# The attention output product as three rounded products: its weights split into high and low parts on ScalarE and GpSimd

**Trace summary.** How to read it: one execution, slowest core, us unless ns; L and a number is a source line. 1 busy time by engine, 2 the same in 40 slices (tenths; PEclk the granted TensorE clock), 3 DMA queues, 4 the chain that set the end, 5 groups by cost and what they waited for, 6 DMA issues and landing times.

```text
span 1003.6 us, 14121 instructions
## 1 busy us (share of the span) xinstructions
PE 974.6 (97%) x5768; PEld 804.4 (80%) x5768; DVE 537.2 (54%) x730; ACT 454.3 (45%) x645; POOL 92.1 (9%) x75
## 2 busy tenths in 40 slices
PE   8999999899999999999999999999999999999998
PEld 8997649677788699975686777887999578999997
DVE  2105637543698452254563348986568536566554
ACT  3344314532576354333352337765487343433330
POOL 0380000000000045530000000000013000000000
PEclk9999999999999999999989999999999999999999
DMA  9900404977797466041169777964223706544531
GB/s 290 307 29 1 168 1 152 347 262 292 286 405 310 136 183 185 9 123 50 42 252 336 268 292 287 409 251 168 85 84 127 276 18 224 195 167 174 204 124 42
DMA packets 113400, 189.72 MB, mean 189 GB/s; under 512 B 24865, under 2 KB 55729, under 8 KB 113217
## 3 DMA queue, kind: packets, MB, share of 16 engines
q1 hardware_dynamic: 111552, 184.23, 50.9%
q0 software_dynamic: 1504, 2.73, 1.1%
q10 hardware_dynamic: 288, 1.98, 0.5%
HBM read 187.89 MB, written 1.05 MB: 188 GB/s over the span
## 4 chain that ended last, share of the span: by engine, by line
PE 86%; DMA 5%; DVE 3%; ACT 3%; issue 1%; SPq 1%; DVEq 0%; ACTq 0%
PE bank L1210 73%; DMA WE<-in_exp_w_gate_up 5%; PE bank L1251 2%; PE bank L1581 1%; PE bank L1611 1%; PE bank L1299 1%; DVE BL L1993 1%; PE bank L1595 1%; PE bank L1281 1%; ACT BH L894 1%; PE bank L1285 1%; PE bank L1264 1%; PE bank L1309 1%; ACT AC L863 0%; PE bank L1275 0%
## 5 line engine op out<-in xcount | busy, mean ns | idle before, releaser
L1993 DVE TENSOR_TENSOR BL<-WE,BH 128x2048 fp32r<-128x2048 f32 x72 | 164.3, 2289 | 42.9 <-ACT BH L894 42.2
L894 ACT CAST BH<-WE 128x2048 fp32r<-128x2048 f32 x72 | 137.2, 1908 | 41.1 <-PE bank L1210 23.9
L1210 PE MATMUL bank<-BH,XSA 128*128 128x512 f32 x256 | 82.0, 392 | 2.2 <-DVE BL L1993 2.2
L1210 PE MATMUL bank<-BH,XSB 128*128 128x512 f32 x256 | 81.7, 390 | 0.0
L742 POOL TENSOR_TENSOR QL<-WE,QH 128x2048 fp32r<-128x2048 f32 (+2 forms) x12 | 49.4, 4127 | 339.0 <-ACT QH L885 339.0
L1210 PE MATMUL bank<-WB,XT 128*128 128x512 f32 x160 | 70.4, 595 | 3.2 <-ACT XT L964 1.4
L1210 PE MATMUL bank<-XTH,WH 128*128 128x256 f32 x256 | 72.6, 284 | 0.8 <-DVE XTL L2147 0.8
L1210 PE MATMUL bank<-XTL,WH 128*128 128x256 f32 x256 | 72.4, 283 | 0.0
L1210 PE MATMUL bank<-XTH,WL 128*128 128x256 f32 x256 | 72.4, 283 | 0.0
L1210 PE MATMUL bank<-XTH,QH 128*128 128x256 f32 x224 | 64.0, 286 | 0.4 <-DVE XTL L1932 0.4
L1210 PE MATMUL bank<-XTH,QL 128*128 128x256 f32 x224 | 63.4, 283 | 0.0
(11 more groups left out here) (360 smaller groups left out, 2395.1 us busy)
## 6 DMA issues: line engine op xcount, KB each, us to landing
WE<-in_exp_w_gate_up SPq DMA_DIRECT2D x64, 1024.0 KB, 9.8
WE<-in_exp_w_down SPq DMA_DIRECT2D x32, 1024.0 KB, 7.4
WE<-in_w_up SPq DMA_DIRECT2D x16, 1024.0 KB, 5.1
WE<-in_w_down SPq DMA_DIRECT2D x16, 1024.0 KB, 5.6
WE<-in_w_in SPq DMA_DIRECT2D x7, 2048.0 KB, 8.3
WE<-in_w_in SPq DMA_DIRECT2D x8, 1024.0 KB, 8.5
WB<-in_w_out SPq DMA_DIRECT2D x2, 2560.0 KB, 9.5
WE<-in_w_in SPq DMA_DIRECT2D x12, 256.0 KB, 7.1
```

Source lines behind the costliest of these rows:

```text
L894: nc.scalar.copy(BH[pair_of(b)][:, :], raw[b % N_RAW]).then_inc(blk_high[pair_of(b)], 1)
L1210: ins = nc.tensor.matmul(dst, lhsT, rhs, start=first and n == 0, stop=last and n == len(pairs) - 1)
L1993: v.tensor_tensor(BL[pair_of(b)][:, :], raw[b % N_RAW], BH[pair_of(b)][:, :].bitcast(F32), ALU.subtract).then_inc(blk_low[pair_of(b)], 1)
```

**Timings so far.**

- median of three runs: 1005.87 us
- profiled execution: time, span: 1005.4 us, 1003.6 us
- busy: TensorE, VectorE, ScalarE, GpSimd: 97%, 54%, 45%, 9% of the span
- granted TensorE clock, mean: 0.993 of full speed
- ScalarE cast of 128x2048 to a high part (L894): 1908 ns
- VectorE low part of 128x2048 (L1993): 2289 ns
- VectorE scaling of 128x1024 in the layer norm (L1837, L1840): 1.28 us each
- last GpSimd low part of the first layer's projection ends: 68.3 us
- latent attention's probabilities (ScalarE, first layer): 113.36 to 118.63 us

**Reference program.**

```python
for l in range(2):
    (r_q, r_k, r_v, r_g, s_q, s_k, s_v, c_q, c_kv, k_rope) = jnp.split(x @ w_in[l], splits, axis=-1)
    ret_o = retention(rq, rk, r_v, r_g, ret_gn_w[l])              # 4 heads x 64, group norm, gate
    swa_o = sliding_window_sink_attention(...)                     # 6 heads x 64
    mla_o = latent_attention(...)                                  # 6 heads x 64
    mix = jnp.concatenate([ret_o, swa_o, mla_o], axis=-1) @ w_out[l]   # 256x1024 @ 1024x1024
    x = layer_norm(DEEPNORM_ALPHA * x + mix, ln1_g[l], ln1_b[l])
    x = layer_norm(DEEPNORM_ALPHA * x + grouped_moe(x, ...), ln2_g[l], ln2_b[l])
```

**Modification.**

`w_out` is loaded, in four pieces of two chunks, into the buffer `WE` that the projection's raw weights leave, as soon as their low parts are made; before, it went to `WB` after the latent values. ScalarE rounds each piece into `OUT_H` (in `WB`): three pieces ahead of the copies of the sliding window's probabilities, the fourth behind the sliding window's output. GpSimd subtracts and puts `OUT_L` in the place of the raw piece. ScalarE's copies of the heads' outputs from PSUM now round them (`ATT_H`), and a VectorE subtraction beside each gives `ATT_L` and frees the bank. Each matmul of `mix` becomes three. The square of the retention norm stands behind the third of six heads' exponentials of latent attention, its logarithm and root behind the fourth. Three one-input VectorE operations are replaced by two-input ones or merged.

```diff
+OUT_ORDER = (1, 2, 0, 3)
...
+        out_raw = WE[:, 0:KD * D]
+        OUT_H, OUT_L = over("OUT_H", "WB", 0, [P, KD, D]), over("OUT_L", "WE", 0, [P, KD, D])
+        ATT_H, ATT_L = over("ATT_H", "XT", 0, [P, KD, SEQ]), over("ATT_L", "WE", KD * D, [P, KD, SEQ])
...
-                sp.wait_ge(ret_roped, (l + 1) * 2)
-                sp.wait_ge(*full("mla_v1", l))
-                sp.dma_start(w_out[:, 0:C_MLA, :], wo[:, 0:C_MLA, :]).then_inc(wout_in, 16)
-                sp.dma_start(w_out[:, C_MLA:KD, :], wo[:, C_MLA:KD, :]).then_inc(wout2_in, 16)
+                for u in (7, 8, 9):
+                    sp.wait_ge(unit_low[u % 3], projected(l, u))
+                for c in OUT_ORDER:
+                    sp.dma_start(out_raw.rearrange("p (c n) -> p c n", c=KD)[:, 2 * c:2 * c + 2, :], wo[:, 2 * c:2 * c + 2, :]
+                                 ).then_inc(wout_in, 16)
...
+                for n, c in enumerate(OUT_ORDER):                       # GpSimd
+                    pool.wait_ge(out_high, l * 4 + n + 1)
+                    part = slice(2 * c, 2 * c + 2)
+                    nc.gpsimd.tensor_tensor(OUT_L[:, part, :], out_raw.rearrange("p (c n) -> p c n", c=KD)[:, part, :],
+                                            OUT_H[:, part, :].bitcast(F32), ALU.subtract).then_inc(out_low, 1)
...
+                act.wait_ge(ret_roped, (l + 1) * 2)                     # ScalarE
+                act.wait_ge(wout_in, (l + 1) * 4 * 16)
+                def high_out(c):
+                    part = slice(2 * c, 2 * c + 2)
+                    nc.scalar.copy(OUT_H[:, part, :], out_raw.rearrange("p (c n) -> p c n", c=KD)[:, part, :]).then_inc(out_high, 1)
+                for c in OUT_ORDER[:3]:
+                    high_out(c)
                 for h in range(0, 6, 2):
                     act.wait_ge(*full(f"swa_pT{h}", l))
                     nc.scalar.copy(swa_pT[:, h, :], bank(f"swa_pT{h}")[:, 0:3 * P]).then_inc(*took(f"swa_pT{h}"))
...
-                nc.scalar.copy(XT[:, 4, :], bank("swa_o1")[:, 0:SEQ]).then_inc(*took("swa_o1"))
-                softmax_exp("mla", l, mla_p1, mla_p0, DQ ** -0.5)
+                nc.scalar.copy(ATT_H[:, 4, :], bank("swa_o1")[:, 0:SEQ]).then_inc(att_high, 1)
+                high_out(OUT_ORDER[3])
+                softmax_exp("mla", l, mla_p1, mla_p0, DQ ** -0.5, range(3))
                 act.wait_ge(*read("ret_o", l))
                 nc.scalar.activation(ret_sq, ret_c, ACT.Square).then_inc(gn_squared, 1)
+                softmax_exp("mla", l, mla_p1, mla_p0, DQ ** -0.5, range(3, 4))
                 act.wait_ge(gn_var, l + 1)
                 ...
+                softmax_exp("mla", l, mla_p1, mla_p0, DQ ** -0.5, range(4, 6))
...
-                    return product(bank(f"mix{n}")[:, :], [(XT[:, k, token(n // 2)], w_out[:, k, cols]) for k in chunks], first, last)
-                pe.wait_ge(wout_in, (l + 1) * 16)
+                    return product(bank(f"mix{n}")[:, :], [pair for k in chunks for pair in (
+                        (ATT_H[:, k, token(n // 2)], OUT_H[:, k, cols]), (ATT_H[:, k, token(n // 2)], OUT_L[:, k, cols]),
+                        (ATT_L[:, k, token(n // 2)], OUT_H[:, k, cols]))], first, last)
+                pe.wait_ge(out_low, l * 4 + 2)       # before the sliding window's piece; + 3 before retention's, + 4 before the last
...
-                softmax_maxima("mla", l, link, mla_p1, mla_p0, DQ ** -0.5)
+                def low_heads(n, job, part):                            # VectorE
+                    w = (part.stop - part.start) * SEQ
+                    dve.wait_ge(att_high, l * 5 + n)
+                    v.tensor_tensor(ATT_L[:, part, :], bank(job)[:, 0:w].rearrange("p (a b) -> p a b", b=SEQ),
+                                    ATT_H[:, part, :].bitcast(F32), ALU.subtract).then_inc(*took(job))
+                softmax_maxima("mla", l, link, mla_p1, mla_p0, DQ ** -0.5, low_sliding)   # low_heads 1, 2 between the two maxima
...
-                link(v.tensor_scalar(gmu, gmu, 1.0 / HD, None, ALU.mult))
-                v.tensor_tensor(ret_c, ro, spread(gmu, 2, [P, 8, HD]), ALU.subtract).then_inc(*took("ret_o"))
+                v.scalar_tensor_tensor(ret_c, spread(gmu, 2, [P, 8, HD]), -1.0 / HD, ro, ALU.mult, ALU.add).then_inc(*took("ret_o"))
...
+                low_heads(3, "ret_oT", slice(0, 2))                     # ahead of softmax_norm("mla")
...
+                low_heads(4, "mla_o0", slice(5, 7))                     # behind the evacuations of mla_pT
+                low_heads(5, "mla_o1", slice(7, 8))
```

More of the change, by code:

```diff
@@ L534, in build @@
             "rows_high", "rows_low", "gsel_ready", "sel_made", "gates_ready", "order_ready"))
+        out_high, out_low, att_high = sem("out_high"), sem("out_low"), sem("att_high")
         counts_in, small_gathered = sem("counts_in"), sem("small_gathered")
@@ L561, in spread @@
             return ap.unsqueeze(axis).to_broadcast(shape)
-        DVE_LINKS = 35
+        DVE_LINKS = 34
         def unit(m):
@@ L823, in _, with softmax_exp @@
             act.dma_start(ident, a["tables"][:, 0:P]).then_inc(ident_in, 16)
-            def softmax_exp(name, l, p1, p0, scale):
-                act.wait_ge(maxed[name], l + 1)
-                for h in range(6):
+            def softmax_exp(name, l, p1, p0, scale, heads=range(6)):
+                if heads[0] == 0:
+                    act.wait_ge(maxed[name], l + 1)
+                for h in heads:
                     nc.scalar.activation(p0[:, h, :], p0[:, h, :], ACT.Exp, bias=nmx[name][:, 0, h:h + 1], scale=scale,
@@ L833, in softmax_exp @@
                     ins = nc.scalar.activation(sk_e, sk_e, ACT.Exp)
-                ins.then_inc(expd[name], 1)
+                if heads[-1] == 5:
+                    ins.then_inc(expd[name], 1)
             def high_up(slot, raw):
@@ L952, in _ @@
                 act.wait_ge(*full("swa_o0", l))
-                nc.scalar.copy(XT[:, 2:4, :], bank("swa_o0")[:, :]).then_inc(*took("swa_o0"))
+                nc.scalar.copy(ATT_H[:, 2:4, :], bank("swa_o0")[:, :]).then_inc(att_high, 1)
                 act.wait_ge(*full("swa_o1", l))
-                nc.scalar.copy(XT[:, 4, :], bank("swa_o1")[:, 0:SEQ]).then_inc(*took("swa_o1"))
-                softmax_exp("mla", l, mla_p1, mla_p0, DQ ** -0.5)
+                nc.scalar.copy(ATT_H[:, 4, :], bank("swa_o1")[:, 0:SEQ]).then_inc(att_high, 1)
+                high_out(OUT_ORDER[3])
+                softmax_exp("mla", l, mla_p1, mla_p0, DQ ** -0.5, range(3))
                 act.wait_ge(*read("ret_o", l))
                 nc.scalar.activation(ret_sq, ret_c, ACT.Square).then_inc(gn_squared, 1)
+                softmax_exp("mla", l, mla_p1, mla_p0, DQ ** -0.5, range(3, 4))
                 act.wait_ge(gn_var, l + 1)
@@ L962, in _ @@
                 nc.scalar.activation(grs, grs, ACT.Exp, scale=-0.5).then_inc(gn_rooted, 1)
+                softmax_exp("mla", l, mla_p1, mla_p0, DQ ** -0.5, range(4, 6))
                 act.wait_ge(*full("ret_oT", l))
-                nc.scalar.copy(XT[:, 0:2, :], bank("ret_oT")[:, :]).then_inc(*took("ret_oT"))
+                nc.scalar.copy(ATT_H[:, 0:2, :], bank("ret_oT")[:, :]).then_inc(att_high, 1)
                 for h in range(0, 6, 2):
@@ L968, in _ @@
                 act.wait_ge(*full("mla_o0", l))
-                nc.scalar.copy(XT[:, 5:7, :], bank("mla_o0")[:, :]).then_inc(*took("mla_o0"))
+                nc.scalar.copy(ATT_H[:, 5:7, :], bank("mla_o0")[:, :]).then_inc(att_high, 1)
                 act.wait_ge(*full("mla_o1", l))
-                nc.scalar.copy(XT[:, 7, :], bank("mla_o1")[:, 0:SEQ]).then_inc(*took("mla_o1"))
+                nc.scalar.copy(ATT_H[:, 7, :], bank("mla_o1")[:, 0:SEQ]).then_inc(att_high, 1)
                 deviations(l, 0)
@@ L1470, in _ @@
                 pe.wait_ge(*read("ret_oT", l))
+                pe.wait_ge(out_low, l * 4 + 3)
                 for n in range(4):
@@ L1475, in _ @@
                 attend("mla", mla_pT, lambda h, t: mla_v[:, t, h * MLA_VD:(h + 1) * MLA_VD])
-                pe.wait_ge(wout2_in, (l + 1) * 16)
+                pe.wait_ge(out_low, l * 4 + 4)
                 for job in ("mla_o0", "mla_o1"):
@@ L1775, in _ @@
             pe.wait_ge(*read("att1", l))
-            pe.wait_ge(wout_in, (NL + 1) * 16)
+            pe.wait_ge(wout_in, (4 * NL + 1) * 16)
             for n in range(4):
@@ L1779, in _ @@
                 out_part(n, range(4), True, False)
-            pe.wait_ge(wout2_in, (NL + 2) * 16)
+            pe.wait_ge(wout2_in, 2 * 16)
             pe.wait_ge(lru_mix, 1)
@@ L1862, in softmax_scores, with softmax_maxima @@
                                     spread(mask[:, P:2 * P], 1, [P, k, P]), ALU.add).then_inc(*took(job))
-            def softmax_maxima(name, l, link, p1, p0, scale):
+            def softmax_maxima(name, l, link, p1, p0, scale, between=None):
                 for job in (f"{name}_s1_{n}" for n in range(3)):
@@ L1867, in softmax_maxima @@
```

(12 more changed lines are left out.)

**Effect.** New time over old: 0.9938, so faster.

The changed kernel takes 999.56 us, the median of five runs (997.43 to 1001.14), beside 1006.07 us for the kernel before (five runs; 1005.87 was the median of the first three): a ratio of 0.9938, with a 95% interval of 0.9918 to 0.9958. The forecast was 996.2 us with a range of 993.0 to 1000.5, so the direction held, the range held with 0.9 us to spare, and the gain is two thirds of the one forecast. The profiled execution took 997.43 us, its span is 995.6 us.

A forecast was written before the change was run, and what follows sets the result against it. The prediction took each layer's mixer to be bound by TensorE's output product, 28 us a layer. Of 7.5 us less matmul, waits and layer norm left about 5 per layer, 9.7 in two layers: 996.2 us, range 993.0 to 1000.5.

The forecast's parts named there:

- 7.5 us of matmul less per layer: Output product in each layer's mixer: three rounded products take 0.64 us instead of 0.86, pieces become about 7.7, 5.2, 7.7 us.
- The waits for low parts: Between ScalarE's copy and TensorE's piece: VectorE adds about 0.7 us before the second piece, about 0.5 before the third.
- The layer norm of the first tile: End of the last product: VectorE's two layer-norm scalings of 1.28 us stand before the last additions; 1.3 us taken off.
- The sum: Gain per layer after the waits and layer norm are taken off: about 5 us, 9.7 us in two layers.
- The preparation fits: Ahead of TensorE's pieces: casts fill ScalarE's idle 6.34 us, GpSimd's low parts come in time, retention norm done about 121 us.
- The rival: GpSimd's low parts at half rate, landing at 121 and 140 us; each layer loses 2 us; slower by over 0.3%: 0.04.

**Why the prediction was right, and where its sum was too large.**

**The main cause: TensorE's output product.** One float32 matmul over 512 columns (two records of 0.43 us) became three of rounded operands, and the three cost less than the one: 0.68 us in place of 0.86. Per layer the pieces for the sliding window, retention and latent attention took 10.36, 7.13 and 10.55 us before, and 8.25, 5.74 and 8.43 after. With the float32 products put back alone, and everything else of the change kept, the pieces returned to 10.36, 7.13 and 10.55 us and the kernel took 1008.9 us, 10.0 more than the changed kernel and 3.6 more than the kernel before. All of the gain is TensorE's; the rest of the change by itself costs, and two parts of it keep the gain from being lost (last paragraph of this section).

**The step that was mis-sized: 7.5 us of matmul less per layer.** The forecast took 0.213 us for a matmul of rounded operands over 512 columns, from the difference in duration between matmuls of 256 and of 512 columns (106 ns), and so pieces of 7.7, 5.2 and 7.7 us. The chip starts one such matmul every 0.227 us. Per layer 96 of them make 1.3 us more, and the starts and ends of the pieces some 0.6 (the last matmul of a piece lasts 0.39 us), so that the saving is 5.62 us (2.11 + 1.39 + 2.12) instead of 7.5. The trace of the kernel before had the answer: in its last product, matmuls of rounded operands over 512 columns start at 990.10, 990.32, 990.55, 990.78 and 991.00 us, 0.225 apart. The Trainium skill, on the page "TensorE: Matmul & The Clock Gate", section "Wait — 56ns, not 53.3ns?", gives 215.7 ns for 512 columns back to back at 2.4 GHz; the trace differs, with 227 ns for these rounded matmuls, each with its own weight load.

**The waits for low parts: right.** VectorE now makes the low parts of the heads' outputs between ScalarE's copy and TensorE's piece. The forecast put 0.7 us for that before the second piece and 0.5 before the third; they are 0.72 (from 1.12 to 1.84 us between the pieces) and 0.61 (from 5.76 to 6.37). With the float32 products put back they alone made the mixer 1.34 us longer than before.

**The layer norm of the first tile: right in kind, too large.** The forecast took off 1.3 us because the last product's pieces would come faster than VectorE's layer norm of the first 128 tokens, which then stands before the last additions. Measured is 0.7: from TensorE's end to the end of the last addition it took 0.73 us before and 1.44 after, because the scaling of 1.28 us stands before the additions of the second tile.

**The sum.** 5.62 - 1.33 - 0.71 = 3.58 us a layer, where the forecast had about 5 (9.7 in the two layers). The two mixers together are 7.0 to 7.1 us shorter in each of the three profiled executions of the changed kernel; the three pairs of medians give 6.4 to 6.6. The difference is small beside what varies outside the mixers. From the last addition of a mixer, through the router, to the last of the experts' matmuls that read the buffer `XSA`, the two layers together took 226.9 us in the profiled execution of the kernel before, and 226.5, 227.9 and 230.8 in those of the changed kernel. The first 115 us vary by 1.1 us, and all the rest agrees to 0.1. Whether the change itself makes the router and the experts slower, the one trace of the kernel before can't show. Single runs of one kernel spread over 3 us and more.

**The preparation fits: right, with less room than forecast.** The high and low parts of the weights were to be ready before TensorE needs them, and the retention norm to end under the first piece. GpSimd's second low part was forecast at 112 us and the fourth at 122; they came at 111.5 and 120.6. The rival, GpSimd at half its rate beside VectorE and 1010 us in all, did not occur: 4.54 us a piece, against 4.61 before the change. What was not foreseen is the opposite: VectorE waits for GpSimd. The operation that scales the negated maxima, 128x12 numbers, took 2.40 us instead of 0.17, until GpSimd's piece ended, and put off the exponentials. The retention norm was forecast at 121 us and was done at 122.1, when the first piece had 0.7 us left. That wait was therefore free, and in this the forecast was lucky: it did not name the wait, and 0.7 us more would have put the norm on TensorE's path.

**What the two small parts of the change are worth.** With the square of the retention norm behind all six heads' exponentials the kernel took 1007.24 us, and with the one-input VectorE operations put back 1007.29 (the mean's scaling then waited 3.93 us for GpSimd), both 8.4 us over the changed kernel, and so slower than the kernel before. In both TensorE stood 2.1 us after the end of the first piece in the first layer, until the norm was done. That wait costs twice: the granted clock fell to half behind it, and retention's piece took 8.59 and 8.16 us in the first layer in place of 5.74. With matmuls put into the gap the same piece ran at the full clock in 5.72 us.

**What to carry to other kernels.**

Read the cost of a matmul in a stream from the distance between starts in a stream of the same shape, not from differences of durations. When TensorE's piece becomes shorter, look at once at what else has to be ready at its new end: here 0.7 us of room decided over 8 us, since a wait of 2 us also lowered the clock for the piece behind it. Beside a running GpSimd operation, a VectorE operation within SBUF can cost the rest of GpSimd's time however small it is, with one input or two; where it can be merged into an operation that reads PSUM, as the mean was here, the wait is gone.

**What the runs showed of the hardware that had not been expected.**

- A VectorE operation on 8 or 12 numbers a partition can take as long as GpSimd's running operation: 2.40 and 3.93 us in the first layer, each ending with a GpSimd piece to 0.03 us. A one-input scaling within SBUF and one with two inputs in SBUF waited alike; a reduction from SBUF (0.94 us) and operations with one input in PSUM (0.68 and 0.69) did not. In the second layer a memset follows GpSimd's last subtraction. There the one-input scaling of 8 numbers took 4.83 us, to the end of the memset (464.10 against 464.07 us), while in the changed kernel a multiplication with two inputs in SBUF ran beside that memset in its usual 0.69. The Trainium skill's page "SBUF — State Buffer", section "Who interferes with whom", says that a VectorE instruction with two SBUF inputs contends with a GpSimd instruction that reads SBUF, not with one that only writes it, and that one in a two-port mode and GpSimd block each other for a whole instruction. The trace agrees, down to these sizes, if the one-input scaling runs in such a mode, which no run here shows.
- Around TensorE's gap of 1.8 us with 0.41 busy, in the changed kernel, the clock stayed at 1.00. Behind 4 us with 0.75 busy it was granted at 0.50 for some 6 us. The first wait cost its own length, the second, of 2.1 us, more than twice that with the slower piece behind it.
- ScalarE's cast of a 128x2048 tile beside GpSimd's subtraction kept its length: three in 5.50 us, and 1.90 for the fourth.
